# First input projection fed pair by pair: shift, scale and dense granules in turn

## The edit

The stream now begins with shift granule, scale granule, dense granule, four times over; the later order is the same. Each pair of 128-feature blocks gets its own stored shift and scale (`store_pair`), and `h_high`, `h_ret` and `h_low` of a pair are made as soon as these stand. ScalarE writes `h_ret` instead of VectorE. VectorE scales `x` in place of ScalarE. The input `x` is loaded ahead of the stream, and the chain of `lg` moves behind the four pairs. TensorE runs three small matmuls after each of m = 0, 1 and 2.

```diff
-    plan += ada((0, 1))
+    for kp in range(4):
+        plan += [("ada", 0, kp), ("ada", 1, kp), ("dense", m)]
+        m += 1
...
-            load(0)
-            load(1)
             sp.dma_start(x[:, :, :], x_in.rearrange("(t p) n -> p t n", p=P)).then_inc(x_in_s, 16)
-            for n in range(2, N_OF[M_MOE[0]] + RING):
+            for n in range(N_OF[M_MOE[0]] + RING):
...
# ScalarE
             step(0)
-            h_of(0, h_ret, True, {1: 1, 3: 2})
+            for pair in range(4):
+                act.wait_ge(pair_stored, pair + 1)
+                act.wait_ge(xn_turned, pair + 1)
+                for k in (2 * pair, 2 * pair + 1):
+                    act.activation(h_high[:, k, :], ps[:, 4 + k // 2, (k % 2) * SEQ:(k % 2 + 1) * SEQ], ACT.Identity,
+                                   scale=mod[:, 0, 1, k:k + 1], bias=mod[:, 0, 0, k:k + 1]).then_inc(h_high_s, 1)
+                if pair:
+                    step(pair)
+                for k in (2 * pair, 2 * pair + 1):
+                    act.activation(h_ret[:, k, :], ...).then_inc(h_full, 1)
+                if pair == 0:
+                    act.wait_ge(lg_ready, 1)
+                    act.activation(lg[:, 1, :], lg[:, 0, :], ACT.Exp, scale=-1.0).then_inc(act_chain, 1)
+                    act.wait_ge(lg_ready, 2)
+                    act.activation(lg[:, 3, :], lg[:, 2, :], ACT.Ln).then_inc(act_chain, 1)
...
                     m = 4 * i + j
-                    if m:
+                    if m >= 2:
                         step(m + LEAD)
...
# VectorE
+            def h_low_pair(pair):
+                two = slice(2 * pair, 2 * pair + 2)
+                dve.wait_ge(h_full, 2 * pair + 2)
+                dve.tensor_tensor(h_low[:, two, :], h_ret[:, two, :], h_high[:, two, :].bitcast(F32), ALU.subtract)\
+                   .then_inc(h_low_s, 1)
...
             add_ada(0, 0)
-            add_ada(0, 1)
+            scale_x(0)
+            add_ada(1, 0)
+            store_pair(0)
+            step(0)
+            for kp in (1, 2, 3):
+                add_ada(0, kp)
+                h_low_pair(kp - 1)
+                add_ada(1, kp)
+                store_pair(kp)
+                if kp == 1:
+                    dve.wait_ge(act_chain, 1)
+                    dve.tensor_scalar(lg[:, 2, :], lg[:, 1, :], 1.0, None, ALU.add).then_inc(lg_ready, 1)
+                step(kp)
+            h_low_pair(3)
             dve.wait_ge(act_chain, 2)
...
             dve.tensor_tensor(lg[:, 5, :], lg[:, 4, :], lg[:, 3, :], ALU.subtract).then_inc(lg_ready, 1)
-            add_ada(0, 2)
...
-            step(0)
-            h_of(0, h_ret, True, {0: 1, 2: 2})
```

More of the change, by code:

```diff
@@ L94, in dense @@
         assert not parts
-    plan += ada((0, 1))
-    dense(24 + 8, ada(range(2, 8)), (4, 6, 8, 10, 12, 13, 14, 15, 16, 17, 18, 19, 20, 21, 22, 23) + 4 * (26,) + (27, 28, 29, 30))
+    for kp in range(4):
+        plan += [("ada", 0, kp), ("ada", 1, kp), ("dense", m)]
+        m += 1
+    dense(20 + 8, ada(range(2, 8)), (0, 2, 4, 6, 8, 9, 10, 11, 12, 13, 14, 15, 16, 17, 18, 19) + 4 * (22,) + (23, 24, 25, 26))
     dense(4 * MOE_GRAN)
@@ L153, in trunk_kernel @@
         c_row = sb("c_row", [P, D])
-        mod_sums = sb("mod_sums", [P, KC])
+        mod_sums = sb("mod_sums", [P, 2, KC])
         small = sb("small", [P, SMALL_N])
@@ L240, in trunk_kernel @@
         ada_dve, ada_pool, ada_scaled = sem("ada_dve"), sem("ada_pool"), sem("ada_scaled")
+        pair_stored = sem("pair_stored")
         set_up, c_ready = sem("set_up"), sem("c_ready")
@@ L243, in trunk_kernel @@
         gate_summed, gate_stored, columns_stored = sem("gate_summed"), sem("gate_stored"), sem("columns_stored")
-        squares_done, std_ready, rstd_ready, xn_ready = sem("squares_done"), sem("std_ready"), sem("rstd_ready"), sem("xn_ready")
-        xn_turned, h_act, h_dve, h_high_s, h_low_s = sem("xn_turned"), sem("h_act"), sem("h_dve"), sem("h_high_s"), sem("h_low_s")
+        squares_done, std_ready, xn_ready = sem("squares_done"), sem("std_ready"), sem("xn_ready")
+        xn_turned, h_act, h_full, h_high_s, h_low_s = sem("xn_turned"), sem("h_act"), sem("h_full"), sem("h_high_s"), sem("h_low_s")
         x_ready, tile_done = sem("x_ready"), sem("tile_done")
@@ L275, in trunk_kernel, with taken @@
         block = ctx.enter_context(nc.Block())
+        def taken(job, kp):
+            return 2 * kp + job + 1 if job < 2 else 4 * job + kp + 1
         def turns(job, kp):
@@ L315, in free_slot @@
                 else:
-                    sp.wait_ge(ada_dve, 4 * kind[1] + kind[2] + 1)
+                    sp.wait_ge(ada_dve, taken(kind[1], kind[2]))
                     if kind[1] in GATE_JOBS:
@@ L337, in _ @@
             sp.dma_start(c_row[0:1, :], c_in).then_inc(c_row_s, 16)
-            load(0)
-            load(1)
             sp.dma_start(x[:, :, :], x_in.rearrange("(t p) n -> p t n", p=P)).then_inc(x_in_s, 16)
-            for n in range(2, N_OF[M_MOE[0]] + RING):
+            for n in range(N_OF[M_MOE[0]] + RING):
                 load(n)
-                if n == 4:
+                if n == 0:
                     sp.dma_start(const[:, 0:P], const_in[:, 0:P]).then_inc(const_s, 16)
-                elif n == 9:
+                elif n == 11:
                     sp.dma_start(const[:, P:], const_in[:, P:]).then_inc(tables_s, 16)
                     sp.dma_start(area[:, 4096:5120], decay_in).then_inc(decay_s, 16)
-                elif n == 10:
+                elif n == 14:
                     load_row(0, (0, G1))
@@ L383, in sum_gate @@
             def sum_gate(job, bank):
-                pe.wait_ge(ada_dve, 4 * job + 4)
+                pe.wait_ge(ada_dve, taken(job, 3))
                 pe.wait_ge(ada_pool, turns(job, 3))
@@ L518, in _ @@
             last.then_inc(c_row_spread, 1)
+            pe.wait_ge(small_s, 16)
+            keep_going(2, 7, small)
             pe.wait_ge(const_s, 16)
             turn_xn(0)
-            pe.wait_ge(ada_dve, 7)
-            keep_going(0, 5, c_row)
             for i in range(6):
@@ L530, in _ @@
                     pe.wait_ge(h_high_s, KC)
-                    pe.wait_ge(h_dve, KC)
+                    pe.wait_ge(h_full, KC)
                 if i >= 2:
@@ L557, in _ @@
                         last = dense_cols_first(m)
+                        if m < 3:
+                            last.then_inc(w_used, 1)
+                            keep_going(4, 3, small)
+                            continue
                     elif i < 2:
@@ L627, in experts @@
                 for k in range(KC):
-                    pe.wait_ge(h_act if k < 4 else h_dve, (4 * layer if k < 4 else 12 * layer + KC) + k % 4 + 1)
+                    pe.wait_ge(h_act if k < 4 else h_full, (4 * layer if k < 4 else 12 * layer + KC) + k % 4 + 1)
                     last = pe.matmul(ps[0:N_EXPERTS, 4, 0:SEQ], router_w[:, k, :], h_moe[:, k, :], start=(k == 0), stop=(k == KC - 1))
@@ L832, in _ @@
                     pe.wait_ge(h_high_s, 2 * KC)
-                    pe.wait_ge(h_dve, 12 + KC)
+                    pe.wait_ge(h_full, 12 + KC)
                 if i == 2:
@@ L908, in h_of @@
                 layer, which = stage // 2, 2 * (stage % 2)
-                act.wait_ge(columns_stored, 2 * stage + 2)
+                act.wait_ge(columns_stored, 2 * stage)
                 to, done, bank = (h_high, h_high_s, 4) if to_split else (tmp, h_act, 0)
@@ L935, in _ @@
             act.activation(c_row[:, :].rearrange("p (b n) -> p b n", b=2), ps[:, 0:2, :], ACT.Silu).then_inc(c_row_ready, 1)
+            act.wait_ge(x_in_s, 16)
+            for t in range(TT):
+                act.activation(xn[:, t, :], x[:, t, :], ACT.Square, accum_out=ssq[:, t:t + 1]).then_inc(squares_done, 1)
             act.wait_ge(c_ready, 1)
[L937 to L941, removed]
             act.wait_ge(set_up, 1)
-            square_and_root(0)
             for t in range(TT):
-                act.wait_ge(rstd_ready, t + 1)
-                act.activation(xn[:, t, :], x[:, t, :], ACT.Copy, scale=rstd[:, t:t + 1]).then_inc(xn_ready, 1)
+                act.wait_ge(squares_done, t + 1)
+                act.activation(std[:, t:t + 1], ssq[:, t:t + 1], ACT.Sqrt, scale=1.0 / D, bias=eps[:, :]).then_inc(std_ready, 1)
             step(0)
-            h_of(0, h_ret, True, {1: 1, 3: 2})
+            for pair in range(4):
[7 more added lines that the diff above has]
+                for k in (2 * pair, 2 * pair + 1):
+                    act.activation(h_ret[:, k, :], ps[:, 4 + k // 2, (k % 2) * SEQ:(k % 2 + 1) * SEQ], ACT.Identity,
+                                   scale=mod[:, 0, 1, k:k + 1], bias=mod[:, 0, 0, k:k + 1]).then_inc(h_full, 1)
+                if pair == 0:
[3 more added lines that the diff above has]
+                    act.activation(lg[:, 3, :], lg[:, 2, :], ACT.Ln).then_inc(act_chain, 1)
             for i in range(6):
@@ L1169, in add_ada @@
                 pool.wait_ge(ada_scaled, turns(job, kp))
```

(40 more changed lines are left out.)

## The program it belongs to

```python
c_act = jax.nn.silu(c)
mod = c_act @ w_ada[i] + b_ada[i]                       # (1, 6144): six jobs of 1024
sh1, sc1, g1, sh2, sc2, g2 = [m[:, None, :] for m in jnp.split(mod, 6, axis=-1)]
h = _rmsnorm(x, norm_g[i, 0]) * (1 + sc1) + sh1
proj = h @ w_in                                         # ret_w_in: 1024 x 6144, columns q, k, v, gate
log_gamma = jax.nn.log_sigmoid(decay_logit.astype(jnp.float32))
```

## The kernel as it stood

| what | value |
|---|---|
| median of 3 runs | 1073.34 us (1073.03 to 1074.38) |
| the profiled execution's own time | 1072.72 us |
| its span in the profile | 1070.7 us |
| busy: PE / DVE / ACT / POOL | 1033.4 / 902.1 / 656.7 / 126.6 us |
| share of the chain that ended last: PE / DVE / DMA / ACT | 86% / 7% / 3% / 2% |
| mean DMA rate | 313 GB/s |

### Profiler output for the unedited kernel

How to read it: one execution, slowest core, us unless ns; L and a number is a source line. 1 busy time by engine, 2 the same in 40 slices (tenths; PEclk the granted TensorE clock), 3 DMA queues, 4 the chain that set the end, 5 groups by cost and what they waited for, 6 DMA issues and landing times.

```text
span 1070.7 us, 13295 instructions
## 1 busy us (share of the span) xinstructions
PE 1033.4 (97%) x5148; PEld 861.0 (80%) x5148; DVE 902.1 (84%) x888; ACT 656.7 (61%) x548; POOL 126.6 (12%) x92
## 2 busy tenths in 40 slices
PE   2999999999999999999999999999999999999997
PEld 1998886787888888888868898998788888888885
DVE  6988769878989989898876688677789998999986
ACT  4833355435777777777755443345567776777774
POOL 0174012000000000001002344412000000000100
PEclk9999999999999999999999999999999999999999
DMA  9967888671999989999946764747449999899992
GB/s 370 419 267 310 318 336 348 268 293 40 361 385 376 388 314 398 374 365 398 404 190 286 321 256 184 290 168 303 171 172 376 357 401 372 325 393 364 391 380 84
DMA packets 48290, 335.01 MB, mean 313 GB/s; under 512 B 5467, under 2 KB 5723, under 8 KB 8802
## 3 DMA queue, kind: packets, MB, share of 16 engines
q1 hardware_dynamic: 46786, 329.38, 78.4%
q0 software_dynamic: 576, 1.60, 0.8%
q10 hardware_dynamic: 864, 3.15, 0.7%
HBM read 330.41 MB, written 4.19 MB: 313 GB/s over the span
## 4 chain that ended last, share of the span: by engine, by line
PE 86%; DVE 7%; DMA 3%; ACT 2%; issue 2%; POOL 0%; SPq 0%; DVEq 0%; POOLq 0%
PE ps L694 32%; PE ps L414 19%; PE ps L719 16%; PE ps L499 9%; DMA ring<-stream_dram 3%; DVE ring L1253 2%; PE ps L608 2%; DVE w_low L302 2%; PE ps L473 1%; PE ps L704 1%; PE ps L861 1%; PE ps L480 1%; ACT w_high L294 1%; PE ps L552 1%; PE ps L664 0%
## 5 line engine op out<-in xcount | busy, mean ns | idle before, releaser
L302 DVE TENSOR_TENSOR w_low<-ring,w_high 128x2048 fp32r<-128x2048 f32 x260 | 605.3, 2337 | 95.5 <-ACT w_high L294 93.1
L294 ACT CAST w_high<-ring 128x2048 fp32r<-128x2048 f32 x260 | 496.1, 1913 | 205.7 <-DMA ring<-stream_dram 49.7
L694 PE MATMUL ps<-w_high,h_high 128*128 128x512 f32 x504 | 158.3, 395 | 0.0
L694 PE MATMUL ps<-w_high,h_low 128*128 128x512 f32 x504 | 156.0, 391 | 0.0
L694 PE MATMUL ps<-w_low,h_high 128*128 128x512 f32 x504 | 135.1, 390 | 0.0
L694 PEld LDWEIGHTS ps<-w_low,h_high 128*128 128x128 f32 x504 | 94.6, 188 | 20.4
L694 PEld LDWEIGHTS ps<-w_high,h_low 128*128 128x128 f32 x504 | 94.6, 188 | 20.1
L694 PEld LDWEIGHTS ps<-w_high,h_high 128*128 128x128 f32 x504 | 92.0, 188 | 17.4
L719 PE MATMUL ps<-w_high,piece_high 128*128 128x512 f32 x256 | 80.2, 392 | 0.0
L719 PE MATMUL ps<-w_high,piece_low 128*128 128x512 f32 x256 | 79.6, 390 | 0.0
L1171 POOL TENSOR_TENSOR ada_acc<-ada_acc,ring 128x1024 f32<-128x1024 f32 x16 | 52.2, 3260 | 228.5 <-DVE ada_acc L1242 160.2
(11 more groups left out here) (221 smaller groups left out, 1340.1 us busy)
## 6 DMA issues: line engine op xcount, KB each, us to landing
ring<-stream_dram SPq DMA_DIRECT2D x308, 1024.0 KB, 7.3
y_kept_dram<-scratch ACTq DMA_DIRECT2D x6, 512.0 KB, 8.1
rows<-gate_bias_dram SPq DMA_DIRECT2D x4, 512.0 KB, 9.4
x<-x_dram SPq DMA_DIRECT2D x1, 1024.0 KB, 9.8
out_dram<-xn SPq DMA_DIRECT2D x4, 256.0 KB, 2.4
area<-decay_dist_dram SPq DMA_DIRECT2D x1, 512.0 KB, 13.0
rows<-final_g_dram SPq DMA_DIRECT2D x1, 512.0 KB, 4.1
const<-const_dram SPq DMA_DIRECT2D x1, 384.0 KB, 12.2
```

The costliest lines, as they stand in the source:

```text
L294: act.copy(w_high[:, m % SPLIT], ring[:, n % RING]).then_inc(high_ready, 1)
L302: dve.tensor_tensor(w_low[:, m % SPLIT], ring[:, n % RING], w_high[:, m % SPLIT].bitcast(F32), ALU.subtract).then_inc(low_ready, 1)
L694: last = pe.matmul(ps[:, 2 * (e % 2) + h, :], a[:, k, (g % 2) * P:(g % 2 + 1) * P], w[:, m % SPLIT, kc, h * 512:(h + 1) * 512], start=(k = ...
```

## Timing with the edit

New time over old: 1.0090, so slower.

| what | before | after |
|---|---|---|
| median (lowest to highest), five runs each, same chip | 1073.34 us (1073.03 to 1074.97) | 1083.88 us (1080.01 to 1085.51) |
| ratio to before, 95% interval | | 1.0090 (1.0074 to 1.0106) |
| profiled execution: time, span | 1072.72, 1070.7 us | 1083.88, 1082.1 us |
| busy PE / DVE / ACT / POOL | 1033.4 / 902.1 / 656.7 / 126.6 us | 1046.1 / 899.9 / 657.3 / 127.0 us |

The change costs 0.90%, which is 9.7 us of 1073.34 (7.9 to 11.4); the medians differ by 10.5 us. No engine got more work to speak of: of the 12.7 us more of TensorE, 9.4 lie in the first 60 us, mostly in slow and extra small matmuls. The loss arises ahead of the attention scores, the matmuls of L552 before and L557 after. They start at 96.55 us before and 107.34 after, 10.8 us apart, and from there to the end of the span it is 974.2 us before and 974.8 after.

What follows compares the result with a forecast made beforehand. TensorE, gapless from 55.60 us, was taken to bound nearly all that follows; m = 4 starting at 60.3 to 61.6 us, plus perhaps 1.4 us at m = 6, gave a 5 to 7.5 us loss: 1079.8 us, range 1075.5 to 1084.0.

Steps and rivals of the forecast that it cites:

- Three waits of about 3 us for the casts: Pairs two to four: VectorE idles about 3 us each, since ScalarE casts the granule only after writing two `h_high` blocks.
- Decay chain done at 55.5 us: VectorE after the four pairs: last remainder done at 53.7 us, then nine `lg` operations of about 0.2 us, to 55.5.
- TensorE starts granule m = 4: After four exponentials of 0.72 us, perhaps a table load, and a 1.90 us cast: 60.3 to 61.6 us instead of 55.60.
- What is gained or lost there reaches the end almost one for one: TensorE from granule m = 4 on: works without a gap, so a shift of that start moves the end about equally.
- TensorE loses 1.4 us at m = 6 behind the rotary products: At m = 6: VectorE's rotary products, now behind the pairs' splits, may cost TensorE another 1.4 us.
- The other side: Casts overlap VectorE's sums, VectorE ends some 10 us sooner, m = 4 starts near 50 us, about 1068 us; faster 0.10.

## Afterwards

### Why the direction was right and the size too small

The forecast was a loss of 6.5 us, to 1079.8 us; the loss was 9.7 us. Its main cause: ScalarE casts each of the granules m = 1 to 3 only after the pair's shift and scale are stored and its `h_high` is written, so VectorE stands still 2.97, 2.87 and 2.87 us. The decay chain (the small operations on `lg`) behind the last pair ends that much later, and so does everything that hangs on it. With the casts alone moved ahead of that wait, the changed kernel took 1074.45 us, 1.0002 of the kernel before (0.9991 to 1.0014).

Point by point:

- **Three waits of about 3 us for the casts.** Right, 8.7 us measured, and shown by the run that removed them.
- **Decay chain done at 55.5 us; TensorE starts granule m = 4, the first behind the four pairs, at 60.3 to 61.6 us.** Nearly: 53.88 and 59.73 us. The table load did fall behind the wait, 1.28 us at 53.95. The Trainium skill, page "ScalarE: Activation LUTs", section "What ACT_TABLE_LOAD costs", states 1283 ns for the load, which the trace shows too, and a drain that makes it 2.66 us; here the exponential began 0.01 us after the load ended, so by the measurement 1.28 us was the price.
- **"What is gained or lost there reaches the end almost one for one", there being the start of m = 4.** This step failed. The start of m = 4 was 4.1 us late, and the gate sum 44 us on (four matmuls that add up the first gate's products) 9.1. With early casts m = 4 started 4.4 us sooner than in the kernel before, at 51.16 us, and the time was the same. With the cast of m = 4 alone moved up, m = 4 came 4.0 us sooner and the time fell by 2.4. Two things come between: the clock (below) and another lane, that is, another chain of work that TensorE meets at the gate sum: exponentials on ScalarE, decay products, gate additions and rotary products on GpSimd with VectorE's splits behind them, and the gate sum on TensorE. In the kernel before its last addition ended 1.5 us ahead of the gate sum; after the change it came 2.95 us too late for TensorE. GpSimd, busy 12% of the span, was left out of the sum.
- **TensorE loses 1.4 us at m = 6 behind the rotary products.** Right lane, wrong place: TensorE did not wait at m = 6, and the loss came as the 2.95 us at the gate sum. With the decay chain moved forward into the third pair a wait at m = 6 did come, 1.35 us, and another of 3.1 us with the cast of m = 4 alone moved up. Without GpSimd's last addition to the gate the time fell by 4.8 us, the wait and the slow clock behind it.
- **Left out: the clock.** After 2.97 us without work TensorE ran m = 4's first matmuls 0.21 us apart instead of 0.12, for 3.1 us, some 1.6 us lost. The granted clock was 0.50 of full speed from 60 to 62.5 us: the two paces are those of 1.2 and 2.4 GHz. The Trainium skill, page "TensorE: Matmul & The Clock Gate", section "What's actually happening", names these two levels, and the trace agrees, with a granted clock of 0.50 beside the 0.21 us and of 1.00 beside the 0.12 us. After the wait at the gate sum four matmuls took 3.65 us instead of 1.88, with the granted clock at 0.50 again from 104 to 107 us. Together that is about 3.4 us. Term by term, the start of m = 4 cost 4.1 us where 4.7 to 6.0 were forecast, the lane 2.95 where 1.4 were, and the clock 3.4 where nothing was. That the median of 1083.88 us still lies in the range, which ended at 1084.0, is luck in part: one term of the sum was too large, one too small, and one was missing.
- **The other side, about 1068 us if the casts overlapped.** They were made to overlap, m = 4 did start near 50 us (51.16), and the time was 1074.45 us, for the same two reasons: the lane through GpSimd and the clock. Only with the last gate addition gone as well (part of the gate's sum left out) did the time fall below the kernel before, to 0.9979 of it (0.9964 to 0.9993).

What stays open: what spreads the runs of the changed kernel over 0.5% (1080.01 to 1085.51 us); the slow clock after the two waits is a candidate, seen in some of the profiled executions and not in others. Early casts together with an early cast of m = 4 were not run, so whether the new order can win with the whole gate sum in place is not shown.

### What to carry to other kernels

When work of two engines is interleaved, write down for each engine in order what it waits for, and issue whatever waits for loads alone (here the cast) ahead of whatever waits for the other engine. When a start moves, follow every lane that leaves it to where it meets the bottleneck again, the little-used engine too: its slack at the meeting point (here 1.5 us) says how much delay is hidden. Bringing the bottleneck engine its first work 15 us sooner (17.29 against 32.34 us) is worth little if the lane that it meets later comes no sooner: with early casts the gate sum stood at 95.32 us, against 94.83 before.

### What the runs showed of the hardware that was not expected

The same wait of TensorE was followed by either clock. After 2.94 to 2.95 us at the gate sum, its four matmuls took 3.65 us in two kernels' profiles (the change as it is, and with early casts) and 1.95 and 1.96 us in two others (with the decay chain early, and with the cast of m = 4 moved up). A cost of some 1.7 us thus comes and goes. In the first two the clock had already fallen once at m = 4, some 44 us earlier, and in the other two it had not; the runs do not show whether that decides.

GpSimd's additions of 128 x 1024 for the first gate took 2.4 us where VectorE read PSUM or stood idle, and 4.25 to 4.34 us beside VectorE's subtractions with both inputs in SBUF. In the kernel after, the last of these, at 99.50 us, is the one for which TensorE waits at the gate sum. The Trainium skill, "GPSIMD Engine Reference", section "1. Specifications", says that the two engines share SBUF interfaces and that instructions of VectorE with two SBUF inputs contend for them; the trace agrees with 2.4 against 4.3 us.
